# Moving the issue of the experts' down matrices from SyncE's queue to ScalarE's

## The chip, the cores and the metric

The kernel is one program on one core of a Trainium2 chip. The core has TensorE (PE), VectorE (DVE), ScalarE (ACT), GpSimd (POOL) and SyncE (SP), and 16 DMA engines which all the queues share. A transfer is issued by an engine, here mostly by SyncE, and signals its end by a semaphore. The metric is the device time of one execution in microseconds (us); lower is better.

## What is computed

One inference step of a two-layer decoder: 512 prompt tokens and 32 sample tokens, 1024 features, all in float32. Layer 0 mixes tokens by a causal convolution module, layer 1 by stick-breaking attention; each layer ends in a mixture of 32 experts. The change touches only the experts' stage, which runs twice, once per layer. Cut to that stage, the reference is:

```python
def hier_moe(x, w_coarse, b_coarse, w_fine, b_fine, w_gate, w_up, w_down):
    """Coarse top-1 group, then top-2 experts inside that group; experts are SwiGLU MLPs."""
    ...
    h = jax.nn.silu(jnp.einsum('nd,edf->nef', xt, w_gate)) * jnp.einsum('nd,edf->nef', xt, w_up)
    y = jnp.einsum('nef,efd->nd', h * comb[:, :, None], w_down)
```

`comb` has two non-zero entries of 32 for each token. An expert has a gate and an up matrix of 1024x256 and a down matrix of 256x1024, each of 1 MiB. So a stage reads 96 MiB of weights, whatever the tokens choose.

## The kernel before

`stage_ffn(K, layer)` is the stage of the experts. It routes the 544 tokens, gives each expert at most 64 places, and then goes over the 32 experts in 16 pairs (`PAIRS`), numbered 0 to 15: pair g holds experts 2g and 2g+1. `program` calls it twice; the names of its semaphores begin with ffn0 and ffn1.

The weights lie in a ring of five slots (`RING`), one expert to a slot (`e % RING`): 2 MiB for gate and up, 1 MiB for down. `load_expert_in` (L1359) issues two transfers of 1 MiB, gate and up (L1363), and `load_expert_down` (L1366) one, down (L1368). All three are 128 partitions of 8 KiB.

What each engine does for pair g, in the order of the program:

- TensorE: `gate_up` (L1459, 32 matmuls of 512 columns) once both experts' gate and up have landed; it then raises `gu`. `rows_turned` (L1452) turns the rows that were gathered for pair g+1. `hidden_turned` (L1465) turns the hidden values. `down` (L1473, 16 matmuls) follows once both experts' down matrices have landed; it raises `y`. The next pair's `gate_up` follows.
- ScalarE: silu of half of the result of `gate_up` (L1663), then a copy of half of the result of `down` (L1667), which raises `ya`.
- VectorE: the product with the up half (L1770), the copy of the turned hidden values (L1774), the rows of the next pair (L1740, L1741), the copy of the other half of the result (L1784).
- GpSimd: an indirect gather of rows for pair g+2 from `rows_in` (L1486) and an indirect store of the results to `rows_out` (L1490).
- SyncE: it stores the normalised rows to `rows_in` (L1495, L1496), and then issues all the weights, pair by pair, as the lines below show.

```python
for g in range(PAIRS):
    for e in (2 * g, 2 * g + 1):
        if e >= RING:
            sp.wait_ge(s["gu"], (e - RING) // 2 + 1)
        load_expert_in(K, sp, layer, e, e % RING, s_in[e % RING])
    for e in (2 * g, 2 * g + 1):
        if e >= RING:
            sp.wait_ge(s["y"], (e - RING) // 2 + 1)
        load_expert_down(K, sp, layer, e, e % RING, s_down[e % RING])
```

The gate and up of expert e may overwrite those of expert e-5 when `gate_up` of the pair of e-5 is done, the down matrix when `down` of that pair is done. All of these loads stand in one queue, so one that has to wait holds back those behind it.

After the last pair, SyncE reads the results back from `rows_out` (L1522) when the last store of GpSimd has landed, and VectorE adds them to the tokens (L1832).

Of the kernel before, what the change touches and what calls it, by code (L numbers as in the profile page):

```python
# [40 lines left out]
NE = NG * EPG  # L41
# [4 lines left out]
RING = 5  # L46
# [1312 lines left out]
def load_expert_in(K, sp, layer, e, u, sem):  # L1359

    into = K.region(A_RING + u * EW, 2, KT, FE)
    for m, name in enumerate(("moe_w_gate", "moe_w_up")):
        sp.dma_start(into[:, m], K.d[name][layer, e].rearrange("(p k) f -> p k f", p=P)).then_inc(sem, 16)  # L1363


def load_expert_down(K, sp, layer, e, u, sem):  # L1366

    sp.dma_start(K.region(A_RING + u * EW + 2 * KT * FE, FE // P, D), K.d["moe_w_down"][layer, e].rearrange("(p j) c -> p j c", p=P)).then_inc(sem, 16)  # L1368


def stage_ffn(K, layer):
# [8 lines left out]
    s = {n: K.sem(L + n) for n in (  # L1380
        "rows", "lt", "lta", "ltd", "logits", "member", "rank", "exp", "exps", "chain", "clear", "late",
        "oh", "idx", "ix", "xt", "xe", "gu", "silu", "h", "ht", "hT", "y", "ya", "yv", "all", "added")}
    o = {n: K.sem(L + "over_" + n) for n in ("oh", "idx", "ix", "gather", "xt", "xe", "gu", "silu", "h", "ht", "hT", "y", "ya", "yv", "store", "sent", "w", "chain")}
    s_in = [K.sem(f"{L}win{u}") for u in range(RING)]
    s_down = [K.sem(f"{L}wdown{u}") for u in range(RING)]
# [106 lines left out]
    with nc.Block() as block:  # L1492
        @block.sync
        def _(sp):
            sp.dma_start(K.hn_dram[0:SEQ].rearrange("(b p) c -> p b c", p=P), HN[:, 0:4, :]).then_inc(s["rows"], 16)  # L1495
            sp.dma_start(K.hn_dram[SEQ:TOK], HN[0:NS, 4, :]).then_inc(s["rows"], 16)  # L1496
            for g in range(PAIRS):
                for e in (2 * g, 2 * g + 1):
                    if e >= RING:
                        sp.wait_ge(s["gu"], (e - RING) // 2 + 1)  # L1500
                    load_expert_in(K, sp, layer, e, e % RING, s_in[e % RING])
                for e in (2 * g, 2 * g + 1):
                    if e >= RING:
                        sp.wait_ge(s["y"], (e - RING) // 2 + 1)
                    load_expert_down(K, sp, layer, e, e % RING, s_down[e % RING])

            sp.wait_ge(s["late"], 1)
            sp.wait_ge(s["y"], PAIRS)
            flag = reg(sp, K.over[0:1, 0:1], 1)
            with sp.If(flag > 0):  # L1510
                with sp.Fori(1, 1 + OVERS) as c:
                    with sp.Fori(0, PAIRS) as g:
                        n = PAIRS * c + g - PAIRS
                        sp.wait_ge(o["y"], n + 1)
                        for u in range(2):
                            load_expert_in(K, sp, layer, 2 * g + u, u, o["w"])
                            load_expert_down(K, sp, layer, 2 * g + u, u, o["w"])
            Y = K.region(A_RING, NB, 2, D)
            sp.wait_ge(s["all"], 1)
            for b, r in enumerate(ROWS):  # L1520
                for j in range(2):
                    sp.dma_start(Y[0:r, b, j, :], K.y_dram[TOK * j + P * b:TOK * j + P * b + r]).then_inc(s_back[b], 16)  # L1522
# [128 lines left out]
        @block.scalar  # L1651
        def _(act):
            a = nc.scalar
            act.wait_ge(s["lt"], 1)
            a.activation(lt[0:NR, 0:2 * P], lt_ps[0:NR, 0:2 * P], ACT.Copy).then_inc(s["lta"], 1)
            act.wait_ge(s["exp"], 1)
            a.activation(ex, ex, ACT.Exp).then_inc(s["exps"], 1)
            a.preload_act_table_set("silu_and_others")
            for g in range(PAIRS):
                act.wait_ge(s["gu"], g + 1)  # L1660
                if g >= 1:
                    act.wait_ge(s["h"], g)
                a.activation(gs, flat(K.ps[g % 2][:, 0:FE]), ACT.Silu).then_inc(s["silu"], 1)  # L1663
                act.wait_ge(s["y"], g + 1)
                if g >= 2:
                    act.wait_ge(s_store[g % 2], 16 * (g // 2))
                a.activation(yo[g % 2][:, 0:512], K.ps[4][:], ACT.Copy).then_inc(s["ya"], 1)  # L1667

            act.wait_ge(s["late"], 1)
            flag = reg(act, K.over[0:1, 0:1], 1)  # L1670
            with act.If(flag > 0):
                with act.Fori(0, OVERS * PAIRS) as n:
                    act.wait_ge(o["gu"], n + 1)
                    K.settle(act)
                    a.activation(gs, flat(K.ps[0][:, 0:FE]), ACT.Silu).then_inc(o["silu"], 1)
                    act.wait_ge(o["y"], n + 2)
                    act.wait_ge(o["sent"], n + 1)
                    K.settle(act)
                    a.activation(yo[0][:, 0:512], K.ps[4][:], ACT.Copy).then_inc(o["ya"], 1)
            square_sums(K, act, s["added"], 2, [K.region(A_HN + D * b, D) for b in range(NB)])  # L1680
# [208 lines left out]
```

## Time and profile before

| what | us |
|---|---|
| median of 3 runs (lowest, highest) | 1507.26 (1503.51, 1507.39) |
| the profiled execution's own time | 1506.07 |
| its span in the profile | 1504.3 |
| first expert stage: first SyncE issue to last `down` | 316.3 to 599.3 |
| second expert stage: first SyncE issue to last `down` | 1183.8 to 1466.3 |

Over the whole span PE is busy 79%, DVE 36%, ACT 17%, POOL 8%. Queue q1, which is SyncE's, carries 291.87 MB; q0, GpSimd's, 17.85 MB; q10, which is ScalarE's, 0.16 MB, in the first stage of the program. The span is the time from the first to the last instruction of the profile. In the views, "SPq" is SyncE's own instruction stream, "DMA share" the mean busy share of the 16 DMA engines, and PEclk the granted clock of TensorE as a share of 2.4 GHz.

### The profile page before, as it was taken

The page shows a single profiled execution, that of the slowest core. Times are in us where ns is not written, and L with a number is a line of the kernel's source. Part 1 is how long each engine was busy: PE and PEld are TensorE (multiplying, and loading weights), DVE is VectorE, ACT ScalarE, POOL GpSimd, SP SyncE. Part 2 cuts the span into 40 slices and gives each one's busy share as a digit, 9 for nine tenths or more (in the row PEclk, how much of TensorE's full clock was granted, in tenths as well). Part 3 has the DMA queues.
Part 4 walks back from the last instruction along what each step waited for, and adds up shares of the span by engine and source line. Part 5 has one row for each costly group of instructions (what it writes and reads, how often), then busy time and mean ns, then how long its engine had stood idle before and what let it go on. Part 6 is the DMA issues. An engine that isn't in the chain of part 4 may idle for free. (4 is left out here: it accounts for less than half of the span.)

```text
span 1504.3 us, 15293 instructions
## 1 busy us (share of the span) xinstructions
PE 1194.2 (79%) x5704; PEld 671.6 (45%) x5704; DVE 537.1 (36%) x966; ACT 258.7 (17%) x471; POOL 125.0 (8%) x202
## 2 busy tenths in 40 slices
PE   2999997857978887289999566599999579888870
PEld 1766763333423332168888444255543333333330
DVE  1499983143322221400000433157600432222115
ACT  3211114120000000300000322156600200000002
POOL 0300010001111110000000100022300011111100
PEclk9999998958998999589999888789999679999995
DMA  6313100059999995332222687550000599999965
GB/s 187 60 57 107 61 1 7 0 227 418 418 420 420 421 420 228 126 98 70 70 70 84 222 292 267 178 161 1 1 1 0 198 418 419 420 421 421 419 254 200
DMA packets 110184, 310.75 MB, mean 207 GB/s; under 512 B 22146, under 2 KB 64898, under 8 KB 85528
## 3 DMA queue, kind: packets, MB, share of 16 engines
q1 hardware_dynamic: 100854, 291.87, 50.6%
q0 software_dynamic: 9216, 17.85, 3.1%
q8 instruction: 42, 0.69, 0.2%
q14 instruction: 22, 0.18, 0.0%
q10 hardware_dynamic: 50, 0.16, 0.0%
HBM read 295.56 MB, written 29.02 MB: 216 GB/s over the span
## 5 line engine op out<-in xcount | busy, mean ns | idle before, releaser
L1459 PE MATMUL psum<-arena 128*64 128x512 f32 x1024 | 260.6, 667 | 64.4 <-DMA arena<-moe_w_up 61.7
L1459 PEld LDWEIGHTS psum<-arena 128*64 128x64 f32 x1024 | 89.3, 153 | 233.7 <-issue 230.1
L387 PE MATMUL psum<-arena 128*128 128x272 f32 x768 | 178.7, 396 | 6.7 <-DMA arena<-sb_w_qkv 6.7
L387 PEld LDWEIGHTS psum<-arena 128*128 128x128 f32 x768 | 147.5, 192 | 37.9 <-issue 7.1
L1770 DVE TENSOR_TENSOR arena<-arena,psum 128x256 f32<-128x256 f32 x32 | 13.5, 421 | 313.8 <-ACT arena L1663 313.8
L1473 PE MATMUL psum<-arena 128*64 128x512 f32 x512 | 116.9, 598 | 8.4 <-DVE arena L1774 8.4
L1116 PE MATMUL psum<-arena 128*128 128x272 f32 x512 | 120.7, 397 | 2.1 <-DVE arena L1251 1.1
L1303 DVE SCALAR_TENSOR_TENSOR arena<-arena,vec 128x512 f32<-128x512 f32 x169 | 113.2, 741 | 0.0
L1116 PEld LDWEIGHTS psum<-arena 128*128 128x128 f32 x512 | 97.6, 192 | 24.2 <-issue 4.3
L410 DVE TENSOR_SCALAR arena<-psum 128x272 f32 x24 | 10.6, 442 | 175.1 <-PE psum L387 175.1
L1663 ACT ACTIVATE arena<-psum 128x256 f32<-128x256 f32 x32 | 12.3, 384 | 337.2 <-PE psum L1459 337.2
L953 PE MATMUL psum<-arena 128*128 128x512 f32 (+1 forms) x160 | 69.0, 593 | 1.0 <-PEq L777 1.0
L1490 POOL DMA_INDIRECT rows_out<-arena x32 | 32.2, 1005 | 438.3 <-DVE arena L1784 438.3
L1473 PEld LDWEIGHTS psum<-arena 128*64 128x64 f32 x512 | 33.9, 136 | 66.8 <-issue 54.8
L1184 PE MATMUL psum<-arena 128*128 128x512 f32 x128 | 56.9, 607 | 3.3 <-ACT arena L1235 3.3
L298 PE MATMUL psum<-ident,arena 32*128 32x32 f32 x32 | 9.9, 311 | 60.0 <-ACT arena L271 56.9
L1130 PE MATMUL psum<-arena 128*128 128x512 f32 x126 | 55.5, 593 | 0.0
L166 ACT ACTIVATE arena<-X 128x1024 f32<-128x1024 f32 (+1 forms) x25 | 26.3, 1054 | 152.4 <-DVE X L968 69.1
L1452 PE MATMUL psum<-ident,arena 128*128 128x128 f32 x256 | 38.5, 296 | 14.3 <-DMA arena<-rows_in,arena 14.3
L1452 PEld LDWEIGHTS psum<-ident,arena 128*128 128x128 f32 x256 | 32.0, 194 | 38.8 <-issue 24.3
L914 POOL TENSOR_SCALAR_AFFINE_SELECT arena<-arena 128x128 f32<-128x128 f32 (+1 forms) x96 | 30.8, 346 | 211.7 <-DVE arena L900 192.3
L1667 ACT ACTIVATE arena<-psum 128x512 f32<-128x512 f32 x32 | 19.1, 598 | 167.4 <-PE psum L1473 167.4
(240 smaller groups left out, 1315.8 us busy)
## 6 DMA issues: line engine op xcount, KB each, us to landing
arena<-moe_w_gate SPq DMA_DIRECT2D x64, 1024.0 KB, 19.2
arena<-moe_w_up SPq DMA_DIRECT2D x64, 1024.0 KB, 24.9
arena<-moe_w_down SPq DMA_DIRECT2D x64, 1024.0 KB, 25.3
arena<-cache_k SPq DMA_DIRECT2D x32, 512.0 KB, 4.7
arena<-cache_v SPq DMA_DIRECT2D x32, 512.0 KB, 4.9
arena<-sb_w_qkv SPq DMA_DIRECT2D x24, 512.0 KB, 3.7
arena<-conv_w_pw SPq DMA_DIRECT2D x16, 512.0 KB, 5.3
arena<-rows_out SPq DMA_DIRECT2D x16, 512.0 KB, 6.5
```

The lines of the kernel that those rows point to most:

```text
L166: K.nc.scalar.activation(scratch[b][0:r], K.X[0:r, b, :], ACT.Square, accum_out=K.ss[0:r, b:b + 1])
L387: last = nc.tensor.matmul(K.ps[2 * u + n][:, 0:HALF], wt[u][:, k, :], HT[:, k, n * HALF:(n + 1) * HALF], start=(k == 0), stop=(k == KT - 1))
L914: return nc.gpsimd.affine_select(out=x, in_=x, compare_op=ALU.is_gt, fill=0.0, base=0, pattern=[[0, n], [1, P]] if n > 1 else [[1, P]], ch ...
L953: last = nc.tensor.matmul(K.ps[g % 8][0:r, :], src[:, k, b * P:b * P + r], w[:, k, n * 512:(n + 1) * 512], start=(k == 0), stop=(k == KT - 1))
L1116: last = mm(K.ps[2 * h + n][:, 0:HALF], K.c_w[ct % 3][:, k, h, :], HT[:, k, n * HALF:(n + 1) * HALF], start=(k == 0), stop=(k == KT - 1))
L1130: last = mm(taps(ct)[:], diag[ct % 2][:, j, :], stream(ct, j), start=(j == 0), stop=(j == n - 1))
L1184: last = mm(K.ps[4 + i % 4][:], C[:, k, b, 0:P], K.w2[:, k, n * 512:(n + 1) * 512], start=(k == 0), stop=(k == KT - 1))
L1303: last = v.scalar_tensor_tensor(out=y, in0=x, scalar=wj, in1=y, op0=ALU.mult, op1=ALU.add)
L1452: last = nc.tensor.transpose(xt_ps[:, k, :], xr[:, k::KT], K.ident[:])
L1459: last = mm(out[half[q], :].rearrange("t (m f) -> t m f", m=2), xe[:, k, half[q]], wgu[u][:, :, k, :], start=(k == 0), stop=(k == KT - 1))
L1473: last = mm(K.ps[4 + n][half[q], :], hT[:, j, half[q]], wd[u][:, j, n * 512:(n + 1) * 512], start=(j == 0), stop=(j == NJ - 1))
L1490: return nc.gpsimd.indirect_dma_start(K.y_dram, bass.IndirectOffsetOnAxis(ap=idx[:, g, 1:2], axis=0), y, None, bounds_check=2 * TOK - 1, o ...
```

## The change

Both expert stages change in the same way. SyncE's loop loses the down matrices with their waits for `y`. ScalarE issues the first five down matrices at the head of its part, ahead of everything else it does there, and in pair g, behind the copy that raises `ya`, those of experts 2g+5 and 2g+6. The waits on semaphores are the same as before, term for term. The loop for the overflow (which runs only where an expert has more than 64 tokens) stays with SyncE.

```diff
@@ SyncE
                     if e >= RING:
                         sp.wait_ge(s["gu"], (e - RING) // 2 + 1)
                     load_expert_in(K, sp, layer, e, e % RING, s_in[e % RING])
-                for e in (2 * g, 2 * g + 1):
-                    if e >= RING:
-                        sp.wait_ge(s["y"], (e - RING) // 2 + 1)
-                    load_expert_down(K, sp, layer, e, e % RING, s_down[e % RING])
@@ ScalarE
             a = nc.scalar
+            for e in range(RING):
+                load_expert_down(K, act, layer, e, e, s_down[e])
             act.wait_ge(s["lt"], 1)
@@ ScalarE, in the loop over the pairs
                 a.activation(yo[g % 2][:, 0:512], K.ps[4][:], ACT.Copy).then_inc(s["ya"], 1)
+                for e in (2 * g + RING, 2 * g + RING + 1):
+                    if e < NE:
+                        act.wait_ge(s["y"], (e - RING) // 2 + 1)
+                        load_expert_down(K, act, layer, e, e % RING, s_down[e % RING])
```

On SyncE, in the first expert stage, the loads of experts 4 to 7 stand like this before (a row is an instruction; what is in brackets is the semaphore it waits for):

```order
48 L1363 DMA arena<-moe_w_gate 128x2048
49 L1363 DMA arena<-moe_w_up 128x2048
50 L1363 DMA arena<-moe_w_gate 128x2048 [waits ffn0_gu]
51 L1363 DMA arena<-moe_w_up 128x2048
52 L1368 DMA arena<-moe_w_down 128x2048
53 L1368 DMA arena<-moe_w_down 128x2048 [waits ffn0_y]
54 L1363 DMA arena<-moe_w_gate 128x2048 [waits ffn0_gu]
55 L1363 DMA arena<-moe_w_up 128x2048
56 L1363 DMA arena<-moe_w_gate 128x2048 [waits ffn0_gu]
57 L1363 DMA arena<-moe_w_up 128x2048
```

and the same experts in the changed kernel:

```order
46 L1363 DMA arena<-moe_w_gate 128x2048
47 L1363 DMA arena<-moe_w_up 128x2048
48 L1363 DMA arena<-moe_w_gate 128x2048 [waits ffn0_gu]
49 L1363 DMA arena<-moe_w_up 128x2048
50 L1363 DMA arena<-moe_w_gate 128x2048 [waits ffn0_gu]
51 L1363 DMA arena<-moe_w_up 128x2048
52 L1363 DMA arena<-moe_w_gate 128x2048 [waits ffn0_gu]
53 L1363 DMA arena<-moe_w_up 128x2048
```

The gate of expert 6 stood behind a down matrix that waits for `y`; now only `gu` holds it.

On ScalarE, the head of the first expert stage in the difference of the two programs:

```order
-L1651 UNCONDITIONAL_BRANCH [waits barrier_Pool_Activation_PE_DVE_SP_release]
-L1655 ACTIVATE arena<-psum 40x256 [waits ffn0_lt]
...
+L1647 UNCONDITIONAL_BRANCH [waits barrier_Pool_Activation_PE_DVE_SP_release]
+L1368 DMA arena<-moe_w_down 128x2048 x5
+L1653 ACTIVATE arena<-psum 40x256 [waits ffn0_lt]
+L1655 ACT_TABLE_LOAD
+L1655 ACTIVATE arena<-arena 128x25 [waits ffn0_exp]
+L1656 ACT_TABLE_LOAD
+L1661 ACTIVATE arena<-psum 128x256 [waits ffn0_gu]
+L1665 ACTIVATE arena<-psum 128x512 [waits ffn0_y]
+L1368 DMA arena<-moe_w_down 128x2048 [waits ffn0_y] x2
```

Five issues now stand ahead of ScalarE's first copy, and two behind each copy of a result.

## Rows read from the trace of the kernel before

**Rows 1.** Page, DMA share in 40 slices (9: 90% or more); then one stretch's busy time
```profile
DMA  6313100059999995332222687550000599999965
...
core 0: us, PE busy (x) PEld busy (x) DVE busy (x) ACT busy (x) POOL busy (x), PEclk, DMA share, GB/s
510.00:540.00 30.00, 23.91 (x120) 9.69 (x118) 8.52 (x14) 1.96 (x4) 4.05 (x4) 0.89 1.02 422
```

**Rows 2.** Timeline of PE, first stage: start, duration, engine, line; idle before in brackets
```profile
348.81 8.90 PE L1459 MATMUL psum<-arena 128*64 128x512 f32 x32 [1.38 <-DVE arena L1741]
375.64 7.04 PE L1459 MATMUL psum<-arena 128*64 128x512 f32 x32
388.11 7.04 PE L1459 MATMUL psum<-arena 128*64 128x512 f32 x32
416.93 8.78 PE L1459 MATMUL psum<-arena 128*64 128x512 f32 x32 [3.48 <-DMA arena<-moe_w_up]
554.34 8.53 PE L1459 MATMUL psum<-arena 128*64 128x512 f32 x32 [3.09 <-DMA arena<-moe_w_up]
564.82 3.65 PE L1473 MATMUL psum<-arena 128*64 128x512 f32 x16 [0.52 <-DVE arena L1774]
571.13 8.67 PE L1459 MATMUL psum<-arena 128*64 128x512 f32 x32 [2.66 <-DMA arena<-moe_w_up]
586.57 7.09 PE L1459 MATMUL psum<-arena 128*64 128x512 f32 x32 [1.16 <-DMA arena<-moe_w_up]
595.60 3.65 PE L1473 MATMUL psum<-arena 128*64 128x512 f32 x16 [0.52 <-DVE arena L1774]
```

**Rows 3.** The page's part on DMA queues: packets, MB, share of 16 engines
```profile
q0 software_dynamic: 9216, 17.85, 3.1%
```

**Rows 4.** Busy time in short stretches at the end of the first stage; columns as Rows 1
```profile
580.00:581.00 1.00, 1.00 (x10) 0.96 (x9) 0.42 (x1) 0.22 (x1) 0.00 (x0) 1.00 0.72 303
586.00:587.00 1.00, 0.43 (x2) 0.23 (x4) 0.15 (x1) 0.05 (x1) 0.00 (x0) 1.00 0.35 147
590.00:592.00 2.00, 2.00 (x12) 0.86 (x10) 0.00 (x0) 0.00 (x0) 0.00 (x0) 1.00 0.10 39
```

**Rows 5.** Timeline of SyncE's own stream, first stage: start, duration of the issue
```profile
317.29 2.79 SPq L1363 DMA_DIRECT2D arena<-moe_w_gate  x1
323.11 0.96 SPq L1368 DMA_DIRECT2D arena<-moe_w_down  x2
...
329.88 4.30 SPq L1363 DMA_DIRECT2D arena<-moe_w_gate  x1
...
357.75 0.34 SPq L1363 DMA_DIRECT2D arena<-moe_w_gate  x1
...
563.76 5.09 SPq L1368 DMA_DIRECT2D arena<-moe_w_down  x2
```

**Rows 6.** DMA issues: line, engine, operation, count, KB each, median us to landing
```profile
arena<-moe_w_up SPq DMA_DIRECT2D x64, 1024.0 KB, 24.9
arena<-moe_w_down SPq DMA_DIRECT2D x64, 1024.0 KB, 25.3
...
arena<-rows_in,arena POOLq DMA_INDIRECT x32, 10.4
```

**Rows 7.** Timeline of all engines at the head of the first stage
```profile
323.13 0.38 ACT L1655 ACTIVATE arena<-psum 40x256 f32<-40x256 f32 x1 [7.09 <-PE psum L1529]
...
337.12 1.46 POOL L1486 DMA_INDIRECT arena<-rows_in,arena  x1 [9.83 <-issue]
...
345.45 1.97 PE L1452 MATMUL psum<-ident,arena 128*128 128x128 f32 x8 [7.20 <-DMA arena<-rows_in,arena]
```

**Rows 8.** Timeline of PE, end of the second stage; columns as Rows 2
```profile
1421.97 7.09 PE L1459 MATMUL psum<-arena 128*64 128x512 f32 x32 [1.34 <-DMA arena<-moe_w_up]
1438.19 8.63 PE L1459 MATMUL psum<-arena 128*64 128x512 f32 x32 [3.52 <-DMA arena<-moe_w_up]
1453.60 7.09 PE L1459 MATMUL psum<-arena 128*64 128x512 f32 x32 [1.17 <-DMA arena<-moe_w_up]
```

## The prediction

> **What bounds the kernel now.** I began with the waits: in the expert stages, `gate_up` waits for the up matrix to land [rows 2], so I went on to the DMA engines. There the page's row of slices has a 9 all through both expert stages (slices of 37.6 us), and the stretch from 510 to 540 us shows a share of 1.02 at 422 GB/s [rows 1]: all 16 are busy without a gap. TensorE is the slower only at first: `gate_up` of pair 3 (388.11) starts with no idle time [rows 2]. From pair 5 (416.93) on it waits for an up matrix before each of the eleven, 1.2 to 3.5 us in the rows shown [rows 2]. Two neighbours, 554.34 and 571.13, are 16.79 us apart [rows 2]. In one such period pass six matrices of 1 MiB (6.29 MB) and, at 17.85 MB / 64 = 0.28 MB each [rows 3], a gather and a store: 6.85 MB, or 408 GB/s, and 2.57 us per MiB. That is below the mean of 422 [rows 1], so one or a few of the 16 engines are the slow ones, and a load has landed only when its slowest engine is done. The end shows that too: the mean share falls to 0.72 at 580, 0.35 at 586 and 0.10 from 590 to 592 [rows 4]. The slowest engine is done near 591.
>
> So a stage is bounded by bytes: its last byte lands when the slowest engine has moved everything. The order of the bytes decides only what TensorE still has to do then. Before, the last four transfers that matter are gate and up of expert 31 and then the down matrices of 30 and 31. `gate_up` of pair 15 starts at 586.57, when the last up has landed [rows 2], while two down matrices are still on their way until 591 [rows 4]; `down` does not need them until 595.60 [rows 2]. That they are hidden behind the last `gate_up` is what the old order gives.
>
> **What the change does to bytes and rate: nothing.** The same transfers run. The share is at 1.02 already [rows 1], so an earlier issue finds no idle engine to fill. Nor do the engines hold each other back: 303 / 0.72 = 421 at 580 and 147 / 0.35 = 420 at 586 [rows 4] stand against 422 / 1.02 = 414 with all of them busy [rows 1]. I keep the last byte at 591.
>
> **What it does to the order.** SyncE's gate and up loads no longer stand behind a down that waits for `y`. One of two is issued some 6 us earlier (563.76 + 5.09 shows the length of that wait [rows 5]). This only lengthens the line. What matters is that the down matrices leave that line. A transfer on another queue doesn't wait for what is queued on SyncE's: GpSimd's gathers land after 10.4 us, where up loads take 24.9 [rows 6]. How two large queues share an engine no row shows. The bounds are that ScalarE's goes last and that it goes first; I take equal turns, since the transfers are of one shape and size. Then a pair's two downs, issued together at `y`, land within some 2 x 2 x 2.57 = 10 us, inside the period of 16.79, and run ahead as far as the ring lets them. Gate and up pay for it, since the sum of bytes is fixed.
>
> Pair 13: at its landing of the last up, before, the downs up to 25 had landed. Now those up to 28 have (issued at `y` of pair 11), and of 29 and 30, issued some 3 us ago, half a MiB. So 3.5 MiB more have gone ahead: 3.5 x 2.57 = 9.0 us. `gate_up` starts at 554.34 + 9.0 = 563.3 and `down` ends 568.47 - 554.34 = 14.1 us after that [rows 2], at 577.5.
>
> Pair 14: the downs up to 30 have landed, where it was 27: 3 x 2.57 = 7.7, so 571.13 + 7.7 = 578.8. TensorE is free at 577.5, so it waits 1.3 us. With that little idle time ahead `gate_up` takes 7.09 and not 8.67 (at 586.57 it stood behind 1.16 us, at 571.13 behind 2.66 [rows 2]). The pair then takes 595.60 + 3.65 - 586.57 = 12.7 us [rows 2] and ends at 591.5.
>
> Pair 15: the downs 30 and 31 are no longer behind its up but ahead of it, so that this is the last byte: 591 to 591.7 (586.57 + 2 x 2.57). TensorE and DMA are ready at the same time, and `gate_up` starts at 591.6 in place of 586.57: **+5.0 us**. What follows is as before, since no load is left.
>
> Second stage, the same steps [rows 8]: 1421.97 + 9.0 = 1431.0, its down ends 12.7 to 14.1 later, at 1445.1 at the latest; 1438.19 + 7.7 = 1445.9; TensorE is free 12.7 to 14.1 later, 1458.6 to 1460.0; the last up at 1453.60 + 5.1 = 1458.7. So 5.1 to 6.4 later; I take **+6**.
>
> **The small terms, all taken at zero.** ScalarE's issues: 0.96 us for two [rows 5], twice per pair's end at most, behind `ya`. The next silu waits for a `gate_up` of 7 to 9 us [rows 2], and that hides it; even two issues as slow as SyncE's worst, 4.30 us with a full queue [rows 5], would take 8.6 and just hide. At the head, five issues stand ahead of the copy at 323.13 [rows 7], from 316.3 on: 6.8 us. Five at 0.48 take 2.4, and hide. If they take SyncE's 2.79 each [rows 5] they take 14, and the routing and the first `gate_up` come up to 7 us later. The gather before the first `gate_up` took 345.45 - 337.12 = 8.3 us [rows 7]; beside a third queue it may take half as much again, +4. Both go into the same cover: the slowest engine has 15.7 MB of ring, 2.2 of rows and 0.8 of gathers to move, 18.7 / 408 = 46 us, from about 317.5 to 363.5, and the first slot comes free at 357.75 [rows 5]. So the first 4 us cost nothing, and the worst sum of 11 costs 7 us in each stage. Expert 1's up would land with the rows (2.2 MB), four SyncE loads and five downs ahead or beside it: 11.6 MB / 408 = 28.5, at 346, in time for 348.81 [rows 2]. Later gathers are issued a pair and more ahead. The lower bound of all this is zero, since the last byte can't come sooner.
>
> The sum is +11 us: a span of 1504.3 + 11 = 1515.3. The profiled execution took 1506.07, 1.2 below the median of 1507.26, so the median goes to **1518.3**.
>
> **A rule of the notes.** The row on gathers [rows 6] shows that queues are served side by side, and the Trainium skill (DMA: Bandwidth & Descriptors, Queues, rings and completion order) says that a DMA engine takes its queues in turn, a packet from each. By that the downs get equal turns, and the trace agrees as far as it goes. The same page (Issuing engines are not separate DMA queues) says that issuing from several engines saves only the sequencer's time of issue. Read as a rule on the time of a kernel it forecasts no change, 1507; I hold that it says nothing on who is served last.
>
> **Rivals.** (1) *No change.* The two queues are served much in the order of issue, so the downs land about where they did: 0 us, 1507. For it: the downs are issued at the same `y` as before. Against it: the gathers, which pass the line. (2) *Faster: ScalarE's queue gets less than its third.* A pair needs 2 of 6 MiB from it. If it gets less, the downs fall behind and the last bytes are downs 30 and 31. `gate_up` of pair 15 is then over before 591, and its `down` starts there and not at 595.60: 4.6 us less per stage, 9 in all, 1498. It decides from a share under a third on. Nothing in the rows favours ScalarE's queue being the poorer one. A gain of rate would have the same sign, but the engines have no gaps to fill [rows 1]. (3) *Slower still: the downs go first.* Those of 29 and 30 have then also landed before pair 13, 5 MiB ahead, 12.9 us: 567.2, down ends 581.3, and TensorE, not DMA, sets the rest: two pairs without waits, 12.5 us for the first (388.11 - 375.64, two starts without a wait between them [rows 2]), 593.9 against 586.57: +7.3 per stage, 1522. With the price at the head on top, it would reach 1530.
>
> **Chances.** The forecast (1518.3) 0.61; no change 0.17; ScalarE's queue poorer, faster, 0.08; downs first or a price at the head 0.14. Faster by over 0.3% (4.5 us, about what a measurement of this kernel can tell from no change) is rival 2 alone: 0.08. Within 0.3% is rival 1: 0.17. Slower: 0.61 + 0.14 = 0.75. The forecast with its own bounds is 1514 to 1523. The range reaches down to no change and takes in its spread, 1506, and up over "downs first" to 1526; left out are rival 2 and the worst of the head, 0.12 with what lies between.
>
> **What would show it.** Median from issue to landing of the down matrices about 10 us and not 25.3; the wait for up matrices first seen at pair 2 or 3 and not 5; the first `gate_up` within 1 us of 348.8; the last one 5 us later, with the DMA share falling to nothing at the moment that it starts, not 4 us behind it. I am wrong if the DMA share is over 1.02 or GB/s over 430 for long (then a faster rate), if `down` waits for DMA (rival 2), or if the share drops below 1 before the last pair (the ring ran dry).

## The result, and the profile after

The changed kernel takes 1521.38 us (median; 1518.47 to 1525.85) against 1506.17 (1503.51 to 1507.39) for the kernel before, measured beside it: a ratio of 1.0106, 95% interval 1.0077 to 1.0135. It is slower by 1.1%; the forecast was 1518.3. The profiled execution took 1521.66, with a span of 1519.9, at a mean granted clock of 0.889 (0.892 before). The spans differ by 15.6 us.

The page of the changed kernel: the DMA slices, the queues, the group of `gate_up` (busy us, mean ns; idle time ahead and what ended it), and the DMA issues (KB each, median us from issue to landing).

```profile
DMA  6313000069999994332222788440000699999945
...
q1 hardware_dynamic: 91638, 224.76, 39.5%
q10 hardware_dynamic: 9266, 67.28, 10.7%
...
L1459 PE MATMUL psum<-arena 128*64 128x512 f32 x1024 | 266.3, 679 | 69.4 <-DMA arena<-moe_w_up 68.0
...
arena<-moe_w_down ACTq DMA_DIRECT2D x64, 1024.0 KB, 12.5
arena<-moe_w_gate SPq DMA_DIRECT2D x64, 1024.0 KB, 21.3
arena<-moe_w_up SPq DMA_DIRECT2D x64, 1024.0 KB, 27.2
rows_in<-arena SPq DMA_DIRECT2D x2, 2048.0 KB, 16.5
arena<-rows_in,arena POOLq DMA_INDIRECT x32, 14.1
```

The downs, 67 MB, have moved to ScalarE's queue q10. They land in half the time, 12.5 us for 25.3; ups take 27.2 for 24.9 and gathers 14.1 for 10.4 [rows 6]. `gate_up` waits 68.0 us for ups in all, where it was 61.7, and its matmuls take 266.3 us, where they took 260.6. The engines move no more than before: in the middle of the first stage,

```profile
core 0: us, PE busy (x) PEld busy (x) DVE busy (x) ACT busy (x) POOL busy (x), PEclk, DMA share, GB/s
510.00:540.00 30.00, 26.53 (x134) 10.68 (x132) 7.83 (x13) 1.36 (x3) 2.53 (x3) 0.90 1.01 419
```

a share of 1.01 at 419 GB/s stands against 1.02 at 422 [rows 1]. The same bytes at the same rate, and yet a longer stage. Its end tells why. TensorE's timeline of the first stage, pairs 0, 4, 13, 14 and 15 (start, duration; idle time ahead in brackets):

```profile
350.86 9.47 PE L1459 MATMUL psum<-arena 128*64 128x512 f32 x32 [1.38 <-DVE arena L1743]
...
407.92 9.96 PE L1459 MATMUL psum<-arena 128*64 128x512 f32 x32 [4.52 <-DMA arena<-moe_w_up]
...
560.86 8.58 PE L1459 MATMUL psum<-arena 128*64 128x512 f32 x32 [3.01 <-DMA arena<-moe_w_up]
...
577.60 8.75 PE L1459 MATMUL psum<-arena 128*64 128x512 f32 x32 [2.55 <-DMA arena<-moe_w_up]
...
591.79 7.04 PE L1459 MATMUL psum<-arena 128*64 128x512 f32 x32
...
600.79 3.65 PE L1473 MATMUL psum<-arena 128*64 128x512 f32 x16 [0.52 <-DVE arena L1776]
```

The last `gate_up` starts at 591.79 where it started at 586.57 [rows 2], and its `down` at 600.79 for 595.60. It has no wait for DMA ahead: TensorE came to it straight from pair 14. Busy time around that moment, columns as above:

```profile
580.00:585.00 5.00, 5.00 (x24) 1.76 (x22) 0.00 (x0) 0.00 (x0) 0.00 (x0) 0.90 0.58 239
585.00:590.00 5.00, 4.48 (x26) 2.10 (x24) 2.13 (x4) 0.38 (x1) 0.00 (x0) 1.00 0.22 90
590.00:592.00 2.00, 2.00 (x12) 0.72 (x10) 0.00 (x0) 0.00 (x0) 0.00 (x0) 1.00 0.04 8
```

The DMA share is 0.04 from 590 to 592, where it was 0.10 [rows 4]. The trace gives the landings too: before, the last load was the down of expert 31, issued at 568.5 and landed 22.8 us later, at 591.3; now it is the up of expert 31, issued at 569.9 and landed 20.6 us later, at 590.5. The bytes end where they ended before, near 591, but now a whole pair of TensorE's work follows them. Before, the last `gate_up` ran while the last downs landed.

From here on times are also given as **offsets** from a stage's first SyncE issue (316.29 and 1183.80 before, 316.04 and 1190.78 after), since the stages do not start at the same moment in every kernel.

| | before, stage 1 / 2 | after, stage 1 / 2 | later by |
|---|---|---|---|
| `gate_up` of pair 13 | 238.05 / 238.17 | 244.82 / 245.23 | 6.8 / 7.1 |
| `gate_up` of pair 14 | 254.84 / 254.39 | 261.56 / 261.39 | 6.7 / 7.0 |
| `gate_up` of pair 15 | 270.28 / 269.80 | 275.75 / 276.89 | 5.5 / 7.1 |
| end of last `down` | 282.96 / 282.49 | 288.40 / 289.54 | 5.4 / 7.1 |

The stages take 12.5 us of the 15.6.

### The profile page after: what moved, and what is told of

Same layout as the page of the kernel before. It is cut to its first block and busy times, and to the rows that moved or that the text cites. A ratio compares the mean times of both kernels' runs of the same rounds, so it can differ in the third digit from the quotient of the medians.

```text
span 1519.9 us, 15293 instructions
## 1 busy us (share of the span) xinstructions
PE 1197.4 (79%) x5704; PEld 671.1 (44%) x5704; DVE 536.3 (35%) x966; ACT 258.3 (17%) x471; POOL 125.3 (8%) x202
## 5 line engine op out<-in xcount | busy, mean ns | idle before, releaser
L1459 PE MATMUL psum<-arena 128*64 128x512 f32 x1024 | 266.3, 679 | 69.4 <-DMA arena<-moe_w_up 68.0
L1473 PE MATMUL psum<-arena 128*64 128x512 f32 x512 | 116.9, 598 | 8.4 <-DVE arena L1776 8.4
L1490 POOL DMA_INDIRECT rows_out<-arena x32 | 32.2, 1006 | 448.8 <-DVE arena L1786 448.8
L1473 PEld LDWEIGHTS psum<-arena 128*64 128x64 f32 x512 | 33.9, 136 | 66.8 <-issue 54.8
L1452 PE MATMUL psum<-ident,arena 128*128 128x128 f32 x256 | 38.4, 295 | 16.9 <-DMA arena<-rows_in,arena 16.9
## 6 DMA issues: line engine op xcount, KB each, us to landing
arena<-moe_w_down ACTq DMA_DIRECT2D x64, 1024.0 KB, 12.5
arena<-moe_w_gate SPq DMA_DIRECT2D x64, 1024.0 KB, 21.3
arena<-moe_w_up SPq DMA_DIRECT2D x64, 1024.0 KB, 27.2
```

The costliest lines, as they stand in the source:

```text
L1452: last = nc.tensor.transpose(xt_ps[:, k, :], xr[:, k::KT], K.ident[:])
L1459: last = mm(out[half[q], :].rearrange("t (m f) -> t m f", m=2), xe[:, k, half[q]], wgu[u][:, :, k, :], start=(k == 0), stop=(k == KT - 1))
L1473: last = mm(K.ps[4 + n][half[q], :], hT[:, j, half[q]], wd[u][:, j, n * 512:(n + 1) * 512], start=(j == 0), stop=(j == NJ - 1))
L1490: return nc.gpsimd.indirect_dma_start(K.y_dram, bass.IndirectOffsetOnAxis(ap=idx[:, g, 1:2], axis=0), y, None, bounds_check=2 * TOK - 1, o ...
```

## The experiments

Ratios are to the kernel before, run on the same chip; its medians there were 1507.1 to 1508.1. The theory is that of the prediction: the order of the bytes at the end of a stage is the loss. The main rival is the second queue itself: what it takes from the others, or what ScalarE's issues cost, all through the stage.

**The head.** In the changed kernel ScalarE's first five downs move behind its work for the routing.

```diff
-            for e in range(RING):
-                load_expert_down(K, act, layer, e, e, s_down[e])
             act.wait_ge(s["lt"], 1)
             ...
             a.preload_act_table_set("silu_and_others")
+            for e in range(RING):
+                load_expert_down(K, act, layer, e, e, s_down[e])
```

> The changed kernel, but ScalarE issues its first five downs behind its routing work (some 15 us into the stage) and not at its head. Theory: the head is hidden, the stage is bound by bytes; the store of the rows lands again in about 8 us and not 16.5, the first gate_up starts again at 32.5 us into the stage and not at 34.8, and the time is that of the changed kernel within 2 us. Rival (the head is where the second stage's surplus comes from): 3 to 6 us less than the changed kernel.

1521.44 (1518.52 to 1523.47), ratio 1.0085 (1.0067 to 1.0103): the changed kernel's time again. The last `gate_up` is at offsets 276.05 / 277.04. The row that I had expected to move back did not:

```profile
353.86 9.53 PE L1459 MATMUL psum<-arena 128*64 128x512 f32 x32 [1.38 <-DVE arena L1743]
```

The rows' store lands after 7.5 us again, but the first gather now runs beside the downs, and the first `gate_up` is at offset 35.2 (34.8 in the changed kernel, 32.5 before). It costs nothing at the end: in the second stage the first `gate_up` is 2.4 us later than in the changed kernel (offset 34.6 for 32.1), and the last one is at 277.04 for 276.89. The head is not the cause.

**Downs first, in one queue.** The kernel before, with each pair's downs ahead of its gates and ups.

```diff
             for g in range(PAIRS):
                 for e in (2 * g, 2 * g + 1):
                     if e >= RING:
-                        sp.wait_ge(s["gu"], (e - RING) // 2 + 1)
-                    load_expert_in(K, sp, layer, e, e % RING, s_in[e % RING])
-                for e in (2 * g, 2 * g + 1):
-                    if e >= RING:
                         sp.wait_ge(s["y"], (e - RING) // 2 + 1)
                     load_expert_down(K, sp, layer, e, e % RING, s_down[e % RING])
+                for e in (2 * g, 2 * g + 1):
+                    if e >= RING:
+                        sp.wait_ge(s["gu"], (e - RING) // 2 + 1)
+                    load_expert_in(K, sp, layer, e, e % RING, s_in[e % RING])
```

> The kernel before with one queue, but in each pair SyncE issues the two downs ahead of the two gates and ups, so that the up of expert 31 is the last byte. Theory (order of bytes): the last up lands two matrices later, 2 x 2.57 = 5.1 us, less what is left of the 1.2 us wait, so each stage is 4 to 6 us longer and the whole 8 to 12 us slower than before, with no second queue. Rival (the second queue costs): no change, within 2 us.

1535.2 (1531.87 to 1541.16), ratio 1.0187 (1.0165 to 1.0208): the sign of the theory and well over twice its size. SyncE's stream and then two stretches (columns as before) say why:

```profile
330.18 34.32 SPq L1368 DMA_DIRECT2D arena<-moe_w_down  x2
```

```profile
355.00:360.00 5.00, 5.00 (x36) 2.41 (x32) 0.44 (x2) 0.38 (x1) 0.00 (x0) 1.00 0.58 235
360.00:365.00 5.00, 4.79 (x29) 1.77 (x28) 3.82 (x6) 0.60 (x1) 0.00 (x0) 1.00 0.02 3
```

A down that waits for `y` now stands ahead of loads that only need `gu`. The queue emptied behind it and the engines stood still from 360 to 365. So this run mixes two causes and proves neither. It asked for one that changes only the tail.

**Only the tail, in one queue.** The kernel before, with the last pair's loads in the order gate and up of 30, downs 30 and 31, gate and up of 31. No second queue.

```diff
+                if g == PAIRS - 1:
+                    continue
...
+            sp.wait_ge(s["gu"], (NE - 2 - RING) // 2 + 1)
+            load_expert_in(K, sp, layer, NE - 2, (NE - 2) % RING, s_in[(NE - 2) % RING])
+            for e in (NE - 2, NE - 1):
+                sp.wait_ge(s["y"], (e - RING) // 2 + 1)
+                load_expert_down(K, sp, layer, e, e % RING, s_down[e % RING])
+            sp.wait_ge(s["gu"], (NE - 1 - RING) // 2 + 1)
+            load_expert_in(K, sp, layer, NE - 1, (NE - 1) % RING, s_in[(NE - 1) % RING])
```

> The kernel before, one queue, the old order up to pair 14; only in the last pair the order is gate and up 30, down 30, down 31, gate and up 31, so that the up of expert 31 is the last byte. Unlike the run that put the downs first in every pair, some 8 MiB stay queued while SyncE waits for y, so the DMA share should hold at 1.02. Theory (order of bytes): up 31 lands 2 x 2.57 = 5.1 us later, the wait before the last gate_up grows from 1.2 to some 6 us and with it the lower clock adds 1.6, so the last gate_up starts 5 us and the stage ends 5 to 7 us later; 10 to 14 us in all over the kernel before. Rival (only the second queue costs): no change.

1521.76 (1519.73 to 1522.92), ratio 1.0092 (1.0076 to 1.0108). With one queue and four loads in another order the kernel takes the changed kernel's time. TensorE at the end of the first stage (first SyncE issue at 316.66):

```profile
571.20 8.78 PE L1459 MATMUL psum<-arena 128*64 128x512 f32 x32 [2.35 <-DMA arena<-moe_w_up]
...
591.59 9.00 PE L1459 MATMUL psum<-arena 128*64 128x512 f32 x32 [6.00 <-DMA arena<-moe_w_up]
...
602.53 3.65 PE L1473 MATMUL psum<-arena 128*64 128x512 f32 x16 [0.52 <-DVE arena L1784]
```

Pair 14 is where it was [rows 2]. Pair 15 waits 6.00 us for the last up, which is the last byte now, at offsets 274.93 / 274.65; the last `down` ends 6.6 / 6.4 us later than before. SyncE now stands 16.36 us at the last two downs (552.87 to 569.23), with the gate and up of 31 behind them. That could have starved the engines as in the run before, but it did not: the share stays near 1 (columns as before).

```profile
565.00:570.00 5.00, 3.65 (x16) 1.06 (x16) 2.02 (x4) 0.60 (x1) 0.00 (x0) 1.00 0.96 401
575.00:580.00 5.00, 5.00 (x25) 1.81 (x21) 0.00 (x0) 0.00 (x0) 0.00 (x0) 1.00 0.98 408
```

So it is the order that costs here, and the mechanism is enough for the whole effect. The experiments that follow ask whether it is what acts in the changed kernel.

**The last two downs held back.** The changed kernel, with the downs of 30 and 31 issued by ScalarE only when the last up has landed and its copy of pair 14's result is done. The other 30 stay on its queue.

```diff
                 for e in (2 * g + RING, 2 * g + RING + 1):
-                    if e < NE:
+                    if e < NE - 2:
                         ...
+                if g == PAIRS - 2:
+                    act.wait_ge(s_in[(NE - 1) % RING], 32 * ((NE - 1) // RING + 1))
+                    for e in (NE - 2, NE - 1):
+                        load_expert_down(K, act, layer, e, e % RING, s_down[e % RING])
```

> The changed kernel, but the last two downs (30 and 31) are issued only when the up of expert 31 has landed. Theory: up 31 lands about 5 us sooner, at 270.3 us into the stage, but by then TensorE, which got pair 13 late, is the one that is behind; the last gate_up starts without a wait for DMA and only 0 to 2 us sooner per stage, so 0 to 3 us less than the changed kernel. Rival (only the two downs at the very end matter, nothing before): 4 to 5 us less per stage, 8 to 10 in all, back to the kernel before.

1509.53 (1506.3 to 1514.03), ratio 1.0019 (1.0006 to 1.0033). I had expected at most 3 us less than the changed kernel, since TensorE has its own work to do from pair 13 on; it was 12 less, nearly all of the loss. It is the run's rival that came out, and more than its 8 to 10 us: the last two downs alone make nearly all of the loss. That rival is a narrower form of the same theory, the order of the last bytes.

```profile
562.25 8.62 PE L1459 MATMUL psum<-arena 128*64 128x512 f32 x32 [2.98 <-DMA arena<-moe_w_up]
...
576.50 7.09 PE L1459 MATMUL psum<-arena 128*64 128x512 f32 x32
...
589.02 7.04 PE L1459 MATMUL psum<-arena 128*64 128x512 f32 x32
```

Pair 13 is as late as in the changed kernel (offset 245.0, from 317.24). But without two downs ahead of them the ups of pair 14 are there before TensorE is free: its wait of 2.55 us is gone, and its `gate_up` takes 7.09 and not 8.75. That is 4.2 us that I had not counted, and the last `gate_up` comes at offsets 271.78 / 271.44. The stages end 3.9 and 5.5 us sooner than in the changed kernel; the rest of the 12 lies outside them. The two downs were issued at 589.2 and 589.6, when the engines had almost nothing left to move, and landed at 594.2 and 597.9, just ahead of the last `down` at 598.06:

```profile
592.00:594.00 2.00, 2.00 (x12) 0.72 (x10) 0.00 (x0) 0.00 (x0) 0.00 (x0) 1.00 1.10 418
```

So the last byte came 5.7 us later in its stage than in the kernel before, at almost no cost, since it was needed last. With 30 of 32 downs still on ScalarE's queue the kernel is 2.9 us slower than before (by the ratio; 0.9 to 5.0), so the second queue itself can't be the loss.

**The last six downs back on SyncE.** The changed kernel, with downs 26 to 31 on SyncE's queue behind their gates and ups, as before. ScalarE keeps 26 of 32.

```diff
@@ SyncE
                     load_expert_in(K, sp, layer, e, e % RING, s_in[e % RING])
+                if g >= PAIRS - 3:
+                    for e in (2 * g, 2 * g + 1):
+                        sp.wait_ge(s["y"], (e - RING) // 2 + 1)
+                        load_expert_down(K, sp, layer, e, e % RING, s_down[e % RING])
@@ ScalarE
-                    if e < NE:
+                    if e < NE - 6:
```

> The changed kernel, but the downs of the last three pairs (26 to 31) go back to SyncE's queue, behind their gates and ups; ScalarE still issues the other 26 of 32. Theory (order of bytes at the end): the last gate_up starts again 270 us after the stage's first issue, and the whole is within 3 us of the kernel before. Rival (the second queue costs in proportion to what goes through it): 26/32 of the loss stays, 12 us slower than before.

1508.5 (1501.48 to 1512.42), ratio 1.0011 (0.9999 to 1.0023). The loss is gone. The page's DMA issues, then TensorE's timeline:

```profile
arena<-moe_w_down ACTq DMA_DIRECT2D x52, 1024.0 KB, 12.5
...
arena<-moe_w_down SPq DMA_DIRECT2D x12, 1024.0 KB, 21.5
```

```profile
547.92 7.04 PE L1459 MATMUL psum<-arena 128*64 128x512 f32 x32
563.38 8.47 PE L1459 MATMUL psum<-arena 128*64 128x512 f32 x32 [2.81 <-DMA arena<-moe_w_up]
578.86 7.09 PE L1459 MATMUL psum<-arena 128*64 128x512 f32 x32 [1.41 <-DMA arena<-moe_w_up]
```

These are pairs 13 to 15 of a stage that began at 309.14, so the last `gate_up` is at offset 269.72 (269.47 in the second stage), where the kernel before has 270.28 / 269.80. It again waits for its up, with downs behind it. A queue that carries four fifths of the downs, with all of ScalarE's issues at the head and most of the others, costs nothing that can be measured.

**Downs held behind ups all along.** The changed kernel, with ScalarE issuing each pair's downs only when that pair's ups have landed, 0 and 1 ahead of the first pair and no five at the head.

```diff
+            for e in range(2):
+                load_expert_down(K, act, layer, e, e, s_down[e])
             for g in range(PAIRS):
                 ...
-                for e in (2 * g + RING, 2 * g + RING + 1):
-                    if e < NE:
-                        act.wait_ge(s["y"], (e - RING) // 2 + 1)
+                if g + 1 < PAIRS:
+                    act.wait_ge(s_in[(2 * g + 3) % RING], 32 * ((2 * g + 3) // RING + 1))
+                    for e in (2 * g + 2, 2 * g + 3):
                         load_expert_down(K, act, layer, e, e % RING, s_down[e % RING])
```

> The changed kernel, but ScalarE issues the two down matrices of a pair only when the pair's last up has landed, so that the bytes go in the old order while ScalarE's queue, its issues and the second queue stay. Theory (order of bytes): the downs 30 and 31 are again behind the up of expert 31, the last gate_up starts again 270 us after the stage's first issue (270.3 and 269.8 before, 275.8 and 276.9 changed), and the whole is within 3 us of the kernel before. Rival (the second queue or ScalarE's issues cost by themselves): it stays 9 to 15 us slower. If the downs land too late under this wait, TensorE shows idle time before L1473 ended by DMA, a cost that neither theory denies: up to 2 us a pair, which the next wait for an up takes in.

1550.34 (1539.18 to 1556.24), ratio 1.0268 (1.0234 to 1.0303): a miss. The group of `down`:

```profile
L1473 PE MATMUL psum<-arena 128*64 128x512 f32 x512 | 152.3, 749 | 112.8 <-DMA arena<-moe_w_down 110.4 <-DVE arena L1776 2.4
```

`down` waits 110.4 us for its matrices; in the changed kernel it waits for none. The prefetch is gone: with this edit only two of the five down slots are in use at a time, and in the full slices of the stages the rate falls to 369 to 407 GB/s. So this run only shows that downs can't be held back everywhere, and says nothing on the theory.

**Filling the ring earlier.** If the last byte sets the end, the way to a shorter stage is an earlier first byte. The first try: the kernel before, with the first five experts' loads issued by SyncE in the normalisation ahead of the stage (`stage_norm`), and the rows' store on ScalarE's queue at the stage's head.

```diff
@@ stage_norm
+            @block.sync
+            def _(sp):
+                for e in range(RING):
+                    load_expert_in(K, sp, layer, e, e, K.s_in[e])
+                    load_expert_down(K, sp, layer, e, e, K.s_down[e])
@@ stage_ffn, ScalarE
+            act.dma_start(K.hn_dram[0:SEQ].rearrange("(b p) c -> p b c", p=P), HN[:, 0:4, :]).then_inc(s["rows"], 16)
+            act.dma_start(K.hn_dram[SEQ:TOK], HN[0:NS, 4, :]).then_inc(s["rows"], 16)
```

> The kernel before with the first five experts' loads issued by SyncE in the norm stage ahead of each expert stage, some 16 us earlier, when the DMA engines are idle; the store of the rows goes to ScalarE's queue so that it doesn't stand behind them. Theory (a stage is bound by the bytes that are left when the first slot comes free): the ring is full before the first gate_up, whose gather then has DMA for itself and takes 4 to 6 us and not 8.3; the first slot comes free some 3 us sooner and 82 MiB and the gathers are left, so that the last gate_up starts 4 to 9 us sooner in each stage and the whole is 8 to 18 us faster than before. Rival (the stage is bound by its rate from the first gate_up on, with no debt from its head): no change beyond the 3 us of the gather per stage.

1508.04 (1505.5 to 1512.84), ratio 1.0004 (0.9993 to 1.0016). Nothing was gained, where the theory had 8 to 18 us. The rows' store, now beside a full queue, landed after 18.9 us and not 7.5. The first gather was at 340.79 for 337.12 [rows 7], and the first slot free at 361.42 for 357.75 [rows 5]. In the stretch ahead of that the engines had nothing left to load:

```profile
355.00:357.00 2.00, 2.00 (x8) 0.60 (x6) 0.00 (x0) 0.00 (x0) 0.00 (x0) 0.50 0.00 0
```

From the first free slot to the last `gate_up` passed 587.38 - 361.42 = 225.96 us, against 586.57 - 357.75 = 228.82 before: 2.9 us were gained there, and the later first slot took 3.7.

**Rows first, then the ring, both early.** As before it, but SyncE stores the rows in the normalisation as well, ahead of the ring.

```diff
@@ stage_norm, SyncE
+                sp.wait_ge(s_hn, NB)
+                sp.dma_start(K.hn_dram[0:SEQ].rearrange("(b p) c -> p b c", p=P), HN[:, 0:4, :]).then_inc(K.s_rows, 16)
+                sp.dma_start(K.hn_dram[SEQ:TOK], HN[0:NS, 4, :]).then_inc(K.s_rows, 16)
                 for e in range(RING):
```

> The kernel before with the store of the normalised rows and, behind it, the first five experts' loads issued by SyncE inside the norm stage, as soon as the five row blocks are scaled, some 12 us earlier than before; the order of the bytes at the end is the old one. Theory (bytes left when the first slot comes free): the ring is full near 352 us of the old clock and not 363.5, the first gate_up starts where it did, the first slot comes free at 357.75 in place of a debt of 5.7 us; less some 2 us from issue to first byte, each stage ends 3 to 5 us sooner, 6 to 10 us in all (1498 to 1502). Rival (the head gives nothing, as in the run with the rows on ScalarE's queue): no change.

1514.28 (1509.55 to 1515.53), ratio 1.0043 (1.0027 to 1.0059): slower. SyncE's stream and GpSimd's first instruction of the stage:

```profile
313.91 0.46 SPq L1382 DMA_DIRECT2D arena<-moe_w_down  x1
...
315.04 2.11 SPq L1377 DMA_DIRECT2D arena<-moe_w_up  x1
317.19 2.11 SPq L1382 DMA_DIRECT2D arena<-moe_w_down  x1
319.34 2.97 SPq L1377 DMA_DIRECT2D arena<-moe_w_gate  x1
...
324.50 2.11 SPq L1382 DMA_DIRECT2D arena<-moe_w_down  x1
...
327.01 1.84 POOL L1625 MEMSET arena<- 128x1024 f32 x2 [77.21 <-POOLq L268]
```

From the eleventh load on (315.04) an issue takes 2.1 to 3.0 us, where the six before it took 0.45 to 0.60, until 326.6. The block's end waits for all engines, so the stage began at 327.0 and not about 316. From its first free slot to its last `gate_up` passed 592.01 - 366.06 = 225.95 us, against 228.82 before: inside the stage 2.9 us were gained, and the barrier took more.

**The change once more, on that kernel.** The same kernel, with the downs from expert 5 on issued by ScalarE behind `y`, as in the change, and none at its head.

```diff
@@ SyncE
-                for e in (2 * g, 2 * g + 1):
-                    if e >= RING:
-                        sp.wait_ge(s["y"], (e - RING) // 2 + 1)
-                        load_expert_down(K, sp, layer, e, e % RING, s_down[e % RING])
@@ ScalarE
+                for e in (2 * g + RING, 2 * g + RING + 1):
+                    if e < NE:
+                        act.wait_ge(s["y"], (e - RING) // 2 + 1)
+                        load_expert_down(K, act, layer, e, e % RING, s_down[e % RING])
```

> The run with rows and ring early, and the downs from expert 5 on issued by ScalarE behind y, as in the changed kernel. Theory (order of bytes at the end, independent of the head): 12 to 16 us slower than the run with rows and ring early alone. Rival (the loss comes from the five downs at ScalarE's head): as fast as that run, within 3 us.

1524.15 (1519.92 to 1527.13), ratio 1.0112 (1.0095 to 1.0129): 9.9 us over the kernel that it is built on. The loss is there with nothing at all at ScalarE's head, though smaller than the 12 to 16 expected. It is uneven, too: counted from SyncE's first issue, the stages end 5.1 and 2.1 us later than in that kernel, and the remaining 4.1 of the 11.3 us between the two spans lie outside them. So this run supports the theory's sign, and not its size.

**Three experts early.** As two kernels above, but only experts 0 to 2 are loaded in the normalisation; 3 and 4 follow at the head of the expert stage. SyncE is then done with its early issues (315.0) before the block ends.

```diff
+EARLY = 3
...
-                for e in range(RING):
+                for e in range(EARLY):
                     load_expert_in(K, sp, layer, e, e, K.s_in[e])
                     load_expert_down(K, sp, layer, e, e, K.s_down[e])
@@ stage_ffn, SyncE
+            for e in range(EARLY, RING):
+                load_expert_in(K, sp, layer, e, e, s_in[e])
+                load_expert_down(K, sp, layer, e, e, s_down[e])
```

> As the run with rows and ring early, but only the rows and experts 0 to 2 are issued in the norm stage, so that SyncE is done issuing before the stage ends and does not hold its barrier (in that run SyncE was held by its full queue and the expert stage began 11 us late); experts 3 and 4 follow at the head of the expert stage. Theory (bytes left when the first slot comes free): the first gate_up starts within 1 us of where it did before, the ring is full some 10 us sooner, and from the first free slot to the last gate_up it takes 226 us as in that run and not 228.8; the whole is 4 to 10 us faster than before. Rival (the head gives nothing): no change within 2 us.

1502.24 (1495.56 to 1506.78) against 1507.51, ratio 0.9975 (0.9955 to 0.9995): 3.8 us faster than the kernel before by the ratio (0.8 to 6.8), just under the 4 to 10 that were expected, and well below the changed one's 1521.38. Two stretches at the head of the first stage, and TensorE's row of pair 15 (`gate_up` is L1473 here):

```profile
355.00:360.00 5.00, 5.00 (x24) 1.40 (x20) 0.00 (x0) 0.00 (x0) 0.00 (x0) 0.97 0.00 0
360.00:365.00 5.00, 4.80 (x36) 2.71 (x36) 3.57 (x6) 0.38 (x1) 0.00 (x0) 1.00 0.74 261
```

```profile
586.27 8.79 PE L1473 MATMUL psum<-arena 128*64 128x512 f32 x32 [2.73 <-DMA arena<-moe_w_up]
```

From the first free slot (360.32) to the last `gate_up` pass 225.95 us, as in the kernels with all five early. The first stage as a whole comes later in this execution than in that of before, so I count from ScalarE's last activation ahead of it (L274, in this kernel L289: 315.35 and 1182.86 before, 317.61 and 1181.73 now). From there the first `gate_up` of stage 1 comes after 33.5 us in both, as expected, and the stages end 0.9 and 3.5 us sooner than before. The engines now stand idle from 355 to 360, with every slot full: what bounds the head is the first `gate_up`, which frees the first slot, and no longer the bytes. Most of what an earlier ring could bring is spent there.

## Why the prediction was right, point by point

- **Bytes and rate.** Right: 1.01 at 419 GB/s. The last load lands at offsets 275.0 / 274.6 before (a down) and 274.4 / 274.1 after (an up).
- **The place of the loss.** Right: the last `gate_up` came at 591.79 for a forecast of 591.6. "Ready at the same time" held to 1.3 us in the first stage (the last up landed at 590.5) and to 2.8 in the second (1464.9, `gate_up` at 1467.67); TensorE was the later both times. That the order is the cause is shown, not only seen: the tail's order alone makes the loss in one queue, and restoring the tail takes it away with 26 of 32 downs still on ScalarE's queue.
- **How far the downs run ahead.** Equal turns gave a pair's two downs 10 us to land. The median of a down is 12.5, and it hides two values. Of the two issued at 541.0 and 541.4 the first landed after 9.7 us and the second after 15.3; in the three neighbouring pairs it was 9.8 to 11.1 and 15.7 to 16.9. So two MiB took half as long again as equal turns gave. The direction held, but the delay of the ups was too large: +9.0 forecast for pair 13, 6.8 and 7.1 measured; +7.7 for pair 14, 6.7 and 7.0. The count of matrices was right in the first stage. Down 28 landed at 556.7, before `gate_up` of pair 13 (560.86), those of 29 and 30 had been issued at 557.9 and 558.3, and down 30 landed at 574.1, before pair 14 (577.60). So the term that was mis-sized is the price of what goes ahead: for pair 14 three whole matrices made 6.7 us, 2.2 us each and not 2.57. The 2.57 is itself from one period of 16.79; the six periods from pair 8 to pair 14 average 17.17, which would make it dearer still. Why a matrix that goes ahead costs less than that is open.
- **Where the waits begin, and whose turn it is.** The wait for an up matrix begins at pair 4 in the first stage (4.52 us at 407.92) and at pair 3 in the second (apart from 1.56 us before the second stage's first pair), where I had said pair 2 or 3. The Trainium skill (DMA: Bandwidth & Descriptors, Queues, rings and completion order) has an engine take its queues in turn, a packet from each. The landing of 12.5 us beside 21.3 and 27.2 on SyncE's queue agrees in direction. Equal turns by bytes it is not: two MiB took 15.3 us where they would have taken 10.
- **TensorE between pairs 14 and 15.** I had taken 7.09 for `gate_up` of pair 14, behind a wait of 1.3 us. It waited 2.55 and took 8.75. The errors cancelled: the pair began 1.2 us sooner than forecast and took 14.2 us for 12.7. That the last `gate_up` came within 0.2 us of its forecast is in part luck.
- **Second stage.** Forecast +6, measured +7.1. There `gate_up` of pair 14 took 10.07 us, where before it took 8.63 [rows 8]. TensorE's timeline of pairs 14 and 15, and two stretches:

```profile
1452.17 10.07 PE L1459 MATMUL psum<-arena 128*64 128x512 f32 x32 [3.47 <-DMA arena<-moe_w_up]
...
1467.67 7.04 PE L1459 MATMUL psum<-arena 128*64 128x512 f32 x32
```

```profile
1452.00:1455.00 3.00, 2.83 (x8) 1.09 (x10) 0.00 (x0) 0.00 (x0) 0.00 (x0) 0.50 0.95 395
1455.00:1458.00 3.00, 3.00 (x8) 0.81 (x7) 0.00 (x0) 0.00 (x0) 0.00 (x0) 0.50 0.69 279
```

  The granted clock is 0.50 (1.2 GHz) for the 6 us behind that idle time of 3.47. Since TensorE and not DMA sets the end there, the 1.4 us count in full.
- **The head.** In the first stage the first `gate_up` came 2.3 us later (offset 34.8 for 32.5) and not within 1; in the second it came at 32.1 for 32.2. The rows' store took 16.9 us for 7.5 in the first stage, beside the downs. Yet the gather behind it was issued only 1.2 us later in its stage (338.06 for 337.12 [rows 7]), and its rows reached TensorE 9.5 us on for 8.3. It was hidden, as said: the run with the head moved shows a first `gate_up` that is late in both stages, and the same time. ScalarE's five issues took 3.38 us and its copy came at 322.90 for 323.13 [rows 7]; its two issues per pair took 0.83 beside other work.
- **The sum.** 12.5 us in the stages, where 11 were forecast. The other 3.1 of the 15.6 lie outside, in code that the change does not touch: 1.8 between the stages, 1.6 behind the last, and 0.3 less ahead of the first. The forecast put nothing there. From the end of the first stage's last `down` to the next stage's first issue it is 584.6 us before and 586.3 after, and 582.9 to 588.0 in the six kernels run here that leave it alone, so that part is within its own spread. From the end of the second stage's last `down` to the end of the span it is 38.0 before and 39.6 after, and 37.4 to 38.9 in the ten other kernels. That part is a little outside of its spread and stays unexplained. The median rose by 15.2 us where 11 were forecast.
- **The rivals.** "No change" fell: the downs did pass the line. "ScalarE's queue poorer" fell: `down` never waited for DMA. "Downs first" had the size of the second stage (+7.3 forecast, +7.1), and its 1522 is nearer to the total of 1521.38 than my 1518.3. It did not have the cause, since pair 13 came 6.8 and 7.1 later and not 12.9, and the downs of 29 and 30 were on their way and not landed.

One expectation of mine broke on the way more than the others. For the last two downs held back I reckoned with a fixed time for TensorE's two pairs. A wait that is removed also gives back the slow start behind it (7.09 for 8.75). Together they gave 4.0 and 5.5 us at the last `gate_up` of the two stages, and the whole was 12 us less and not 3.

## What to carry to other kernels

In a stage bounded by bytes whose queue never runs dry, the order of the loads decides only what compute is left when the last byte lands, so the last load should be the one needed last, with the longest work already under way; see what lands last before moving a stream to a queue of its own, for a second queue changes who is served first and not the rate. Prefetch that starts earlier helps only until the ring is full, and an issue that stalls holds its engine, and every barrier that waits for that engine. To find the cause of such a loss, change the last few transfers alone, in one queue and in two.

## What the runs showed of the hardware

- Loads on a second queue don't stand behind the backlog of the first. Transfers of 1 MiB of one shape landed in 12.5 us (median) on ScalarE's queue, which held one or two at a time past the head, beside 21.3 and 27.2 on SyncE's. GpSimd's gathers paid for it (10.4 to 14.1), and the rows' store (7.5 to 16.5, and 18.9 when it stood alone on ScalarE's queue beside a full ring's loads).
- Most issues of these transfers take 0.4 to 0.6 us, but with many outstanding they stall: 2.1 to 3.0 us from the eleventh load on in the rows above, near the 2.57 us that a MiB takes to be moved. It is not a plain depth of one queue. In the changed kernel SyncE's issues take 2.63 to 3.68 us from its sixth load on (320.69), with five downs on ScalarE's queue, and before, the first load behind the rows' store took 2.79 [rows 5]. What fills up, no run shows.
- The same 32 matmuls, apart from those of a stage's first pair, took 7.04 to 7.09 us behind up to 1.9 us of idle time in the timelines of all twelve kernels, and either that or 8.8 behind 1.9 to 2.4. Of 155 behind 2.44 us or more, 148 took 8.4 to 10.1, but seven took 7.09, behind 2.44 to 3.98 us; so the idle time just ahead does not decide alone. The granted clock was 0.50 through the first 6 us of the one of 10.07 shown above, and 1.00 through one that took 7.09 behind 3.68 (with ring and rows early and the downs on ScalarE's queue, 446.35 to 453.50). A wait of 3.28 us cost 6.2 in one row of that run (1377.15, 9.99 us).
